# Sums of squares in two rounded passes, and a new order of units, in the latent preparation of an attention layer

## What was changed

For the pairs 1 to 3 (all but the last query head), ScalarE no longer writes the exact square but a rounded one, into one of two slots `sqh`; VectorE squares the copied projection itself and subtracts the rounded square, which leaves the rest `ksl`/`qsl` in the place of the square; TensorE sums both parts with a rounded matrix of ones in two fp32r passes. The lists of units of these pairs are new, VectorE's scaling of a head comes one unit later in the pairs 1 and 2, and some transfers and splits are moved with the list. Counters of some semaphores are merged (not shown).

```diff
+        sqh = [at(f"sqh{i}", [P, KC], a, F32R) for i, a in enumerate((HL + 3 * NKEY, W + 3584))]
+        ksl = at("ksl", [P, NKEY], HL + 2 * NKEY, F32R)
+        qsl = at("qsl", [P, T], M4 + 2 * KT * P + T, F32R)
+        ones_r = at("ones_r", [P, P], SM + 4 * P, F32R)
+        bones_r = at("bones_r", [P, P], SM + 5 * P, F32R)
...
+        MIDDLE_ORDER = ("k0.0 k0.1 late.0 v.0 k0.2 ks0.0 ks0.1 k0.3 p.0 ks0.2 p.1 ks0.3 ps.0 p.2 v.1 k1.0 ps.1 v.2 ps.2 "
+                         "v.3 ks1.0 q0.0 q0.1 k1.1 qs0.0 k1.2 qs0.1 q0.2 ks1.1 ks1.2 r.0 k1.3 qs0.2 v.4 r.1 ks1.3 v.5 q1.0 "
+                         "q1.1 q1.2 v.6 qs1.0 r.2 qs1.1 qs1.2")
+        LAST_ORDER = ("k0.0 late.0 k0.1 k0.2 k0.3 ks0.0 v.0 ks0.1 p.0 ks0.2 p.1 ks0.3 p.2 ps.0 k1.0 v.1 ps.1 v.2 k1.1 "
+                         "ps.2 k1.2 k1.3 v.3 ks1.0 ks1.1 v.4 v.5 ks1.2 ks1.3 v.6 q0.0 q0.1 q0.2 qs0.0 r.0 r.1 qs0.1 qs0.2 "
+                         "r.2 q1.0 q1.1 q1.2 qs1.0 qs1.1 qs1.2")
...
-                order = ["k0", "va", "ks0", "p", "k1", "ps", "vb", "q0", "r", "ks1", "qs0", "q1", "qs1"]
...
+                order = [(u.split(".")[0], int(u.split(".")[1])) for u in (LAST_ORDER if p == MP - 1 else MIDDLE_ORDER).split()]
...
+        HILO = [u for u in PREP if u[0] and u[1] in "kqp" and u[:3] != (MP - 1, "q", 1)]
...
-                wait_taken(pe, (p, kind[0], hp, j))
-                cols = unit_cols(kind, j)
-                last = pe.matmul(ps[:, bank, 0:cols.stop - cols.start], (bones if kind == "ps" else ones)[:, :],
-                                 sq_buf(p, kind, hp)[:, cols], start=True, stop=True)
+                squares, cols = (p, kind[0], hp, j), unit_cols(kind, j)
+                width = cols.stop - cols.start
+                if squares in HILO:
+                    n_ = HILO.index(squares)
+                    w = bones_r if kind == "ps" else ones_r
+                    pe.wait_ge(S("sq_dve"), 2 * n_ + 2)
+                    pe.matmul(ps[:, bank, 0:width], w[:, :], sqh[n_ % 2][:, 0:width], start=True, stop=False)
+                    last = pe.matmul(ps[:, bank, 0:width], w[:, :], sq_lo(kind)[:, cols], start=False, stop=True)
...
+                if PREP[i] in HILO:
+                    act.activation(unit_buf(p, kind, hp)[:, cols], src, ACT.Copy).then_inc(S("unit_raw"), 1)
+                    n_ = HILO.index(PREP[i])
+                    if n_ >= 2:
+                        before = HILO[n_ - 2]
+                        wait_unit(act, (before[0], before[1] + "s") + before[2:])
+                    act.activation(sqh[n_ % 2][:, 0:cols.stop - cols.start], src, ACT.Square).then_inc(S("unit_act"), 1)
+                    return
...
+            if PREP[i] in HILO:
+                n_, cols = HILO.index(PREP[i]), unit_cols(kind, j)
+                square, raw = sq_buf(p, kind, hp)[:, cols], unit_buf(p, kind, hp)[:, cols]
+                dve.wait_ge(S("unit_raw"), n_ + 1)
+                dve.tensor_tensor(square, raw, raw, ALU.mult).then_inc(S("sq_dve"), 1)
+                wait_taken(dve, PREP[i])
+                dve.wait_ge(S("sq_dve"), 2 * n_ + 1)
+                dve.tensor_tensor(sq_lo(kind)[:, cols], square,
+                                  sqh[n_ % 2][:, 0:cols.stop - cols.start].bitcast(F32), ALU.subtract).then_inc(S("sq_dve"), 1)
...
             else:
+                if p < MP - 1:
+                    q_out(0)
+                    k_out(1)
                 v_out()
                 if p == MP - 1:
                     sp.wait_ge(S("v_left"), 64)
                     load_v(sp, 0)
-                k_out(1)
-                q_out(0)
+                    k_out(1)
+                    q_out(0)
                 p_out()
...
+            act.activation(ones_r[:, :], ones[:, :], ACT.Copy)
+            act.activation(bones_r[:, :], bones[:, :], ACT.Copy)
             for u in range(4):
                 act_unit(act, u)
...
                 if PREP[u] == (MP - 1, "ks", 1, 3):
                     head_split(act, 0)
+                if PREP[u] == (MP - 1, "q", 0, 2):
                     q_split(act, 0)
...
             for u in range(len(PREP)):
                 dve_unit(dve, u)
+                if PREP[u - 1][0] in (1, 2):
+                    dve_norm(dve, u - 1)
+                if PREP[u][0] in (0, MP - 1):
+                    dve_norm(dve, u)
```

More of the change, by code:

```diff
@@ L386, in norm_root_act @@
             root = ps[:, SUM_BANKS[j], 0:TC]
-            act.activation(root, root, ACT.Ln, bias=epsc[:, 0:1], scale=1.0 / D).then_inc(S("norm_ln"), 1)
-            act.wait_ge(S("norm_ln"), NCH * n + j + 1)
+            act.activation(root, root, ACT.Ln, bias=epsc[:, 0:1], scale=1.0 / D).then_inc(S("norm_root"), 1)
+            act.wait_ge(S("norm_root"), 2 * (NCH * n + j) + 1)
             act.activation(root, root, ACT.Exp, scale=-0.5).then_inc(S("norm_root"), 1)
@@ L408, in x_root_act @@
             act.activation(ps[:, j, 0:TC], ps[:, j, 0:TC], ACT.Ln, bias=epsc[:, 0:1], scale=1.0 / D)\
-               .then_inc(S("norm_ln"), 1)
-            act.wait_ge(S("norm_ln"), j + 1)
+               .then_inc(S("norm_root"), 1)
+            act.wait_ge(S("norm_root"), 2 * j + 1)
             act.activation(ps[:, j, 0:TC], ps[:, j, 0:TC], ACT.Exp, scale=-0.5).then_inc(S("norm_root"), 1)
@@ L424, in norm_h_dve @@
             if k == 0:
-                dve.wait_ge(S("norm_root"), NCH * n + j + 1)
+                dve.wait_ge(S("norm_root"), 2 * (NCH * n + j + 1))
             root = ps[:, j if n == 0 else SUM_BANKS[j], 0:TC]
@@ L1030, in z_soft @@
                 act.wait_ge(S("z_abs"), u + 1)
-                act.activation(zab[h][:, tc(j)], zab[h][:, tc(j)], ACT.Exp, scale=-1.0).then_inc(S("z_exp"), 1)
-                act.wait_ge(S("z_exp"), u + 1)
+                act.activation(zab[h][:, tc(j)], zab[h][:, tc(j)], ACT.Exp, scale=-1.0).then_inc(S("z_ln"), 1)
+                act.wait_ge(S("z_ln"), 2 * u + 1)
                 act.activation(zab[h][:, tc(j)], zab[h][:, tc(j)], ACT.Ln, bias=ones[:, 0:1]).then_inc(S("z_ln"), 1)
@@ L1296, in z_log @@
                 u = GH * j + h
-                dve.wait_ge(S("z_ln"), u + 1)
+                dve.wait_ge(S("z_ln"), 2 * u + 2)
                 dve.wait_ge(S("z_min"), u + 1)
@@ L1440, in prep_units @@
             if p == 0:
-                order = ["k0", "ks0", "k1", "q0", "va", "ks1", "vb", "qs0", "p", "ps", "q1", "r", "qs1"]
-            else:
-                order = ["k0", "va", "ks0", "p", "k1", "ps", "vb", "q0", "r", "ks1", "qs0", "q1", "qs1"]
[L1444 to L1451, removed]
+                order = [(name, j) for name in ("k0", "ks0", "k1", "q0", "va", "ks1", "vb", "qs0", "p", "ps", "q1", "r", "qs1")
+                         for j in (range(4) if name == "va" else range(4, 7) if name == "vb" else range(parts[name]))]
+            else:
+                order = [(u.split(".")[0], int(u.split(".")[1])) for u in (LAST_ORDER if p == MP - 1 else MIDDLE_ORDER).split()]
+            return [(p, "v" if name[0] == "v" else name.rstrip("01"), int(name[-1]) if name[-1] in "01" else 0, j)
+                    for name, j in order]
         def prep_all():
@@ L1457, in prep_all @@
                 units = prep_units(p)
[L1458 to L1461, removed]
+                for u in units:
+                    if u[1] == "late":
+                        out += late
+                    elif p == MP - 1 or not (u[1:3] == ("qs", 1) and (p == 0 or u[3] == 2) or (p == 0 and u[1] == "r")):
+                        out.append(u)
+                late = [u for u in units if u not in out and u[1] != "late"]
+            return out
         PREP = prep_all()
         AT_UNIT = {u: i for i, u in enumerate(PREP)}
+        HILO = [u for u in PREP if u[0] and u[1] in "kqp" and u[:3] != (MP - 1, "q", 1)]
         ON_DVE = [u[1] in "vr" for u in PREP]
@@ L1535, in sq_buf, with sq_lo @@
             return qsq
+        def sq_lo(kind):
+            return ksl if kind[0] == "k" else qsl
         def unit_buf(p, kind, hp):
@@ L1600, in pe_unit @@
             else:
-                wait_taken(pe, (p, kind[0], hp, j))
-                cols = unit_cols(kind, j)
-                last = pe.matmul(ps[:, bank, 0:cols.stop - cols.start], (bones if kind == "ps" else ones)[:, :],
-                                 sq_buf(p, kind, hp)[:, cols], start=True, stop=True)
+                squares, cols = (p, kind[0], hp, j), unit_cols(kind, j)
[6 more added lines that the diff above has]
+                    last = pe.matmul(ps[:, bank, 0:width], w[:, :], sq_lo(kind)[:, cols], start=False, stop=True)
+                else:
+                    wait_taken(pe, squares)
+                    last = pe.matmul(ps[:, bank, 0:width], (bones if kind == "ps" else ones)[:, :],
+                                     sq_buf(p, kind, hp)[:, cols], start=True, stop=True)
             last.then_inc(S("unit_mm"), 1)
@@ L1642, in dve_unit @@
             bank = unit_bank(i)
-            if kind == "v":
+            if PREP[i] in HILO:
```

(6 more changed lines are left out.)

## The computation

```python
kv = (all_ckv @ w_mla_ukv).reshape(B, T, MLA_HEADS, NOPE_DIM + V_DIM)
k_nope = rmsnorm(kv[..., :NOPE_DIM], mla_kn_norm)
v = kv[..., NOPE_DIM:]
...
q = (cq @ w_uq).reshape(B, L, MLA_HEADS, NOPE_DIM + ROPE_DIM)
q_nope = rmsnorm(q[..., :NOPE_DIM], qn_norm)
q_pe = rope(rmsnorm(q[..., NOPE_DIM:], qp_norm), pos)
```

## Where the time went without the edit

| what | value |
|---|---|
| median of 3 runs | 2756.74 us |
| the profiled execution's own time, its span | 2757.14 us, 2755.4 us |
| granted TensorE clock, mean over the span | 0.997 |
| TensorE busy over the span | 2697.2 us (98%) |
| stretch 1530 to 1575 us (pairs 1 and 2): PE, DVE, ACT busy | 45.00, 16.01, 30.30 us |
| stretch 1575 to 1625 us (pairs 2 and 3): PE, DVE, ACT busy | 50.00, 16.01, 31.22 us |
| stretch 1625 to 1650 us (end of pair 3, start of attention): PE, DVE, ACT busy | 20.07, 10.89, 16.27 us |
| values of a head to memory, issue to landing | 4.4 us (768 KB) |

### One profiled run, no edit

The page is one execution under the profiler, slowest core; times in us unless marked ns, Lnnn a source line. Parts: engine busy times, 40 slices in busy tenths (PEclk is TensorE's granted clock), DMA queues, the critical chain, the costliest instruction groups (busy, mean ns, idle before and its releaser), DMA issues.

```text
span 2755.4 us, 41368 instructions
## 1 busy us (share of the span) xinstructions
PE 2697.2 (98%) x17174; PEld 2600.7 (94%) x17174; DVE 1146.3 (42%) x2203; ACT 905.1 (33%) x1618; POOL 791.0 (29%) x452
## 2 busy tenths in 40 slices
PE   7999999999999999999999999999999999999999
PEld 6899999999999999999998888888999999999999
DVE  6634344463333333333625336555633333333324
ACT  6333332451111111112447666444521111111121
POOL 4121221272222222223422123323532222222221
PEclk9999999999999999999999999999999999999999
DMA  3011101011111111111213353212011111111112
GB/s 105 34 35 37 48 21 49 20 47 47 47 46 47 46 47 46 46 47 46 67 43 121 125 179 115 82 52 71 16 47 47 47 46 47 46 46 47 47 47 80
DMA packets 156539, 156.85 MB, mean 57 GB/s; under 512 B 15137, under 2 KB 137647, under 8 KB 156239
## 3 DMA queue, kind: packets, MB, share of 16 engines
q1 hardware_dynamic: 153935, 152.20, 17.3%
q10 hardware_dynamic: 2432, 2.13, 0.2%
HBM read 128.16 MB, written 26.15 MB: 56 GB/s over the span
## 4 chain that ended last, share of the span: by engine, by line
PE 88%; DVE 6%; ACT 2%; issue 2%; DMA 1%; SPq 0%; POOL 0%; DVEq 0%; ACTq 0%; POOLq 0%
PE ps L302 25%; PE ps L303 24%; PE ps L304 24%; PE ps L1892 2%; PE ps L1603 1%; PE ps L858 1%; PE ps L1876 1%; DVE xT L529 1%; PE ps L845 1%; PE ps L846 1%; PE ps L847 1%; DVE fa L714 1%; PE ps L929 1%; PE ps L914 1%; PE ps L1859 1%
## 5 line engine op out<-in xcount | busy, mean ns | idle before, releaser
L302 PE MATMUL ps<-hh,whi 128*128 128x352 f32 x2664 | 863.8, 324 | 0.8 <-DVE hl L436 0.4
L303 PE MATMUL ps<-hl,whi 128*128 128x352 f32 x2664 | 854.0, 321 | 0.0
L304 PE MATMUL ps<-hh,wlo 128*128 128x352 f32 x2664 | 853.7, 320 | 0.0
L267 POOL TENSOR_TENSOR wlo<-wraw,whi 128x2048 fp32r<-128x2048 f32 (+1 forms) x79 | 361.9, 4580 | 650.6 <-ACT whi L260 621.0
L302 PEld LDWEIGHTS ps<-hh,whi 128*128 128x128 f32 x2664 | 499.8, 188 | 3.8 <-issue 1.3
L303 PEld LDWEIGHTS ps<-hl,whi 128*128 128x128 f32 x2664 | 500.7, 188 | 1.1 <-issue 0.2
L304 PEld LDWEIGHTS ps<-hh,wlo 128*128 128x128 f32 x2664 | 499.5, 187 | 0.0
L529 DVE TENSOR_TENSOR xT<-xT,ps 128x352 f32<-128x352 f32 x720 | 371.8, 520 | 262.1 <-PE ps L304 261.0
L260 ACT ACTIVATE whi<-wraw 128x2048 fp32r<-128x2048 f32 x82 | 157.0, 1915 | 576.2 <-DMA wraw<-w_ffn_in 457.0
L302 PE MATMUL ps<-fahi,whi 128*128 128x352 f32 x1056 | 343.1, 325 | 2.5
L304 PE MATMUL ps<-fahi,wlo 128*128 128x352 f32 x1056 | 340.8, 323 | 0.0
(11 more groups left out here) (310 smaller groups left out, 4148.3 us busy)
## 6 DMA issues: line engine op xcount, KB each, us to landing
wraw<-w_ffn_in SPq DMA_DIRECT2D x88, 512.0 KB, 5.0
wraw<-w_ffn_out SPq DMA_DIRECT2D x44, 512.0 KB, 3.9
wraw<-w_gla_in SPq DMA_DIRECT2D x24, 512.0 KB, 4.5
s_k<-kw SPq DMA_DIRECT2D x8, 784.0 KB, 3.3
akraw<-s_k SPq DMA_DIRECT2D x8, 784.0 KB, 4.3
s_v<-vst SPq DMA_DIRECT2D x8, 768.0 KB, 4.4
av<-s_v SPq DMA_DIRECT2D x8, 768.0 KB, 4.1
aqraw<-s_q SPq DMA_DIRECT2D x8, 528.0 KB, 5.8
```

Source lines behind the costliest of these rows:

```text
L267: pool.tensor_tensor(lo[:, 0:cols], raw[:, 0:cols], hi[:, 0:cols].bitcast(F32), ALU.subtract).then_inc(S("w_lo"), 1)
L302: nc.tensor.matmul(out, w[0], x[0], start=start, stop=False)
L303: nc.tensor.matmul(out, w[0], x[1], start=False, stop=False)
L304: return nc.tensor.matmul(out, w[1], x[0], start=False, stop=stop)
```

## A guess before measuring

The prediction took TensorE to set the time where the change acts. It summed 13.7 us saved by the passes, minus 3.4 for waits and tiles of ones, plus 1.5 at the handover, to 11.8: 2745 us, range 2738 to 2752.

## Timing with the edit

New time over old: 0.9976, so close to no change.

The changed kernel takes 2750.93 us (median of 12 runs, 2749.22 to 2754.49) where the kernel before, run beside it, takes 2758.30 (12 runs, 2755.51 to 2761.60). The ratio is 0.9976 with a 95% interval of 0.9969 to 0.9984. That is 7.4 us faster by the medians and 6.6 by the ratio, clear of the noise, but only some 60 per cent of the 11.8 us that were forecast.

A forecast was written before the change was run, and what follows sets the result against it.

The forecast's parts named there:

- The passes: TensorE's sums of squares, pairs 1 to 3: two rounded passes replace f32 in 48 sums, saving 13.7 us.
- VectorE's waits: TensorE waits some 1.5 us at each of two borders between pairs, 3 in all, through VectorE's in-order work.
- One forecast border: Between middle pairs: the next pair's first value unit comes four units on; its copy waits for values to leave; some 1.5 us.
- where 18 were forecast: VectorE's added square and subtraction per sum, some 0.53 us apiece, about 18 us a pair on top of some 16.
- The strongest way to a slower kernel: VectorE, blocked behind unsent values and unfinished roots, delays the squares' rests 6 us in every pair; about 2763 us.
- The handover to attention: TensorE idles 2.58 and 2.35 us because ScalarE splits late; putting the first split ahead of query units returns 1.5 us.
- The last head's transfer: At the handover to attention, this transfer follows, so 1.5 us come back, not 4.9.
- The tiles of ones: Two new tiles of ones cost 0.4 us.
- The range: Whole kernel's time: 2738 to 2752 us, with 8 chances in 10, around 2745.

The follow-up runs named there:

- the variants: The changed kernel with the split later (2745.12 us), the last query head out first (2750.84), all sums f32 (2757.60), or pair 3 as before (2752.83).

## Review

### Why the prediction was right in direction and too large

**The passes (forecast: 13.7 us saved). Price right, and they are the main cause of the gain.** An f32 sum of 392 columns cost 0.66 us, its two rounded passes cost 0.36. With the new order kept but all sums in f32 the kernel took 2757.60 us, 0.9994 (0.9985 to 1.0003) of the time before; with the passes it takes 2750.93. In pair 2 the stage from key product to key product is 47.36 us before, 47.40 with the order alone, and 44.66 with the passes. The passes in the old order were not run.

**VectorE's waits (forecast: 1.5 us at each of two borders between pairs, 3 in all). Size about right, places mostly not.** Counted against the kernel with the new order and f32 sums, pair 2 keeps 2.74 us of the 4.83 that its 17 sums should save (8 x 0.30 + 9 x 0.27), and pair 1 keeps 2.95 of 4.56 (8 x 0.30 + 8 x 0.27): 3.7 us are lost in the two. In pair 2 the two waits for VectorE's rests that the profile labels with a releaser take 1.45 of the 2.09; the remaining 0.64 is in pieces too small for a label, such as sums that take 0.42 instead of 0.18 behind a short wait. One forecast border is there, smaller than forecast: VectorE waits 1.85 us for the values to leave before it can copy the next ones, and the sum of the third key unit comes 0.90 late. At the border into pair 3, whose list has its first value unit three places later, no wait is labelled. The other wait of pair 2, 0.55, has another cause: a scaling of a key head runs on VectorE ahead of the query squares, and both are slower than elsewhere (2.00 us instead of 1.85, and 1.33 instead of 0.52 for the first square) while GpSimd subtracts the next pair's query weights. Pair 1 has a wait of 0.61 at the same place. No run separates the place of the scaling from that overlap. VectorE's work itself grew by 19.9 us in pair 2 (16.01 to 35.90), where 18 were forecast. The strongest way to a slower kernel, 6 us of waits in every pair, did not come about.

**The handover to attention (forecast: 1.5 us back). This is the step that failed.** It was read as idle time that goes when ScalarE splits earlier; what the split waits for was not looked at. The split of head 0's keys, ScalarE's rounding of the keys of the first head of attention, waits on one counter for all four loads of that head. The keys had landed at about 1607.7 us, but the query and rotary loads overwrite the latents and are issued only when the last key and value units are done, from 1613.81. The new order puts the last value unit behind the last key sum, and the split stands directly behind that sum. ScalarE comes to it at 1615.34 and waits 4.43 us. All query copies of that head are queued behind it, VectorE gets its input late, and TensorE idles 4.68 us and then works at half the clock for 4 us.

An estimate from the stages of the profiles: pair 3 and attention up to its first output projection should have become 5.5 us shorter by the sums alone (8 x 0.30 + 7 x 0.27 by the passes, and two sums of 0.59 that the order moves out of this stage). They became 1.2 us shorter, 123.7 to 122.5, so the handover, with what VectorE's waits cost inside pair 3, took 4.2 us where 1.5 were to come back. With nothing but the split moved behind the three query units, the kernel took 2745.12 us, 5.8 less than the changed kernel: TensorE's wait there is gone, the sums and rotations behind it take 2.72 us instead of 4.98, and the same two stages take 117.1 us, which leaves 1.2 us given back by the handover. So this one instruction's place is what the forecast lacked. That 2745 is also the time that was forecast is in part luck: beside its 25 runs of the kernel before, at 2758.12 us, that kernel gains 13.0 us and not 11.8, as the forecast counted from 2756.74. A counter of its own for the keys would be another remedy; it was not run.

**The last head's transfer (forecast: the reason why 1.5 us and not 4.9 come back).** ScalarE did wait 4.72 us for the transfer of the last query head to memory, but with it issued ahead of the next head's loads it landed after 3.0 us instead of 9.1, and the kernel took 2750.84 us, where the changed kernel takes 2750.93. It is not what holds the gain back, to within the interval of its ratio to the kernel before (0.9967 to 0.9987).

**The tiles of ones, copied once to the rounded type (forecast: 0.4 us lost).** Nothing that the runs resolve: the first key product of pair 1 starts at 1494.03 us in the changed kernel and 1494.53 before, and between 1493.62 and 1495.62 in the variants, whose code ahead of it is that of the changed kernel.

**The range** (2738 to 2752) held the time, near its slow end, and the direction was right. The gain was put at 11.8 us and is 7.4.

### What to carry to other kernels

When a list of units is reordered, follow every wait of the engines that work through it in order, not only the ones that the change is about: an instruction that is moved forward can overtake what it waits for, and whatever is queued behind it on its engine pays. Here the split's own keys had landed 7.6 us before ScalarE came to it; what it overtook was a counter shared with later loads, and those could not be issued before the last reader of the memory that they overwrite was done. Cheaper work on the bounding engine is kept only as far as the engine that feeds it has slack at each point, not on average: VectorE was busy for 38 of 47 us in pair 1, and one long instruction (2.00 us) with a slowed one behind it (1.33) was enough to be late.

### What the runs showed of the hardware

One idle stretch of 4.7 us cost more than itself. The granted clock was 0.50, 1.2 GHz, from 1622 to 1628 us, and work that takes 2.72 us at the full clock took 4.98. With TensorE at work again it was 0.80 from 1628 to 1630 us and 1.00 in the next stretch. The Trainium skill, TensorE: Matmul & The Clock Gate, section "What's actually happening", says that the throttled state is the default and that activity releases it; these rows agree. Not every wait has this price: with the new order and f32 sums TensorE idled 3.01 us at the same handover, and the clock stayed at 1.00 from 1620 to 1656 us.

VectorE's elementwise work slowed down while GpSimd ran its subtractions. In the changed kernel's timeline of VectorE behind the split, where GpSimd has just begun:

```profile
1621.66 1.09 DVE L1677 TENSOR_TENSOR qsq<-qw 128x352 f32<-128x352 f32 x1 [4.11 <-ACT qw L1651]
...
1623.92 1.33 DVE L1677 TENSOR_TENSOR qsq<-qw 128x352 f32<-128x352 f32 x1
...
1626.43 0.51 DVE L1677 TENSOR_TENSOR qsq<-qw 128x352 f32<-128x352 f32 x1
1627.86 0.51 DVE L1697 TENSOR_TENSOR arp<-ps,cos 128x352 f32<-128x352 f32 x1
1628.29 0.63 DVE L1698 TENSOR_TENSOR pw<-pw,cos 128x352 f32<-128x352 f32 x1
1629.03 0.88 DVE L1701 TENSOR_TENSOR pw<-pw,arp 128x352 f32<-128x352 f32 x1
```

The same square takes 0.51 us at best and 1.33 beside GpSimd, whose subtractions of head 0's keys took 4.78 us here and 4.26 in the kernel before. The product that reads one operand from PSUM (L1697) keeps its 0.51. The Trainium skill, SBUF — State Buffer, section "SBUF: two separate sides", says that VectorE with two SBUF inputs and a GpSimd operation that reads SBUF take turns at one pair of ports, which the one that starts first holds for its whole instruction; the rows agree in which operations are hit. The same overlap stands ahead of the wait of 0.55 us in pair 2 (timelines of GpSimd and VectorE):

```profile
1577.19 6.07 POOL L1528 TENSOR_TENSOR uql<-uqraw,uqh 128x384 fp32r<-128x384 f32 x4 [9.99 <-ACT uqh L1521]
...
1580.38 2.00 DVE L1710 SCALAR_TENSOR_TENSOR kw<-kw,par,ksq 128x1568 f32<-128x1568 f32 x1
1582.31 1.33 DVE L1677 TENSOR_TENSOR qsq<-qw 128x352 f32<-128x352 f32 x1
```

GpSimd's subtraction took 3.93 us there in the kernel before. Moving work to VectorE therefore has a price that the rows of an undisturbed stretch don't show.
